# Sums of squares of a context block: sixteen matmuls replaced by a GpSimd tree and two matmuls

## The diff under test

For blocks 8 to 32, GpSimd adds the 16 chunks of squares by a tree: chunks 0 to 7 plus 8 to 15 into `fold` (float32), then 4, 2 and 1 chunk wide in place. The last sum is copied to bfloat16 (`fold_hi`), and the rest of it, sum minus that copy, is written as a second bfloat16 tile (`fold_lo`). TensorE makes two matmuls against the ones instead of 16. The Square of these blocks is queued one job earlier (behind job 4a-19 in place of 4a-18), and the next Square waits for the tree's first addition in place of the matmuls that read `xsq`. The tree's steps wait for one another by a semaphore. Blocks 0 to 7 stay as they were.

```diff
--- before.py
+++ after.py
@@ -198,12 +198,16 @@
             put(2 * a, "h0", a)
             put(2 * a + 1, "h1", a)
         for a in range(8, NP):
-            put(4 * a - 18, "sq", a)
+            put(4 * a - 19, "sq", a)
             put(4 * a - 16, "ss", a)
             put(4 * a - 16, "r", a)
             put(4 * a - 15, "h0", a)
             put(4 * a - 14, "h1", a)
 
+        fold = big[:, 0:2048].bitcast(F32).rearrange("p (k t) -> p k t", t=128)
+        fold_hi = [big[:, 2048 + i * 128:2176 + i * 128] for i in range(2)]
+        fold_lo = [big[:, 2304 + i * 128:2432 + i * 128] for i in range(2)]
+
         def slot(a):
             return a if a < 4 else a % 2
 
@@ -214,7 +218,7 @@
             return 64 if a == 28 else 128
 
         s_c0 = sem("cs0"); s_c1 = sem("cs1"); s_gq = sem("gq"); s_x = [sem(f"x{i}") for i in range(4)]; s_wk = [sem(f"wk{i}") for i in range(8)]; s_wv = [sem(f"wv{i}") for i in range(4)]
-        s_xq = sem("xq"); s_ss = sem("ssx"); s_lx = sem("lx"); s_rx = sem("rx"); s_hh = sem("hh"); s_h = sem("hT"); s_hc = sem("hc")
+        s_xq = sem("xq"); s_ss = sem("ssx"); s_lx = sem("lx"); s_rx = sem("rx"); s_hh = sem("hh"); s_h = sem("hT"); s_hc = sem("hc"); s_tr = sem("tr"); s_hl = sem("hl")
         s_K = sem("K"); s_kq = sem("kq"); s_N = sem("N"); s_ln = sem("lnk"); s_rk = sem("rk"); s_kn = sem("kn")
         s_V = sem("V"); s_ve = sem("ve"); s_z = sem("z")
         s_ks = [sem(f"ks{i}") for i in range(4)]
@@ -542,7 +546,27 @@
             for i in range(2):
                 for j in range(2):
                     pool.dma_start(out=wv[i][:, j * 8:(j + 1) * 8, :], in_=d["w_v"][i][:, j * 8:(j + 1) * 8, :]).then_inc(s_wv[2 * i + j], 16)
+            def tree(a):
+                n, b, s = cols(a), a - 8, a % 2
+                pool.wait_ge(s_xq, a + 1)
+                if b >= 1:
+                    pool.wait_ge(s_hl, b)
+                pool.tensor_tensor(out=fold[:, :, :n], in0=xsq[:, 0:8, :n], in1=xsq[:, 8:16, :n], op=ALU.add).then_inc(s_tr, 1)
+                for j, k in ((1, 4), (2, 2), (3, 1)):
+                    pool.wait_ge(s_tr, 5 * b + j)
+                    pool.tensor_tensor(out=fold[:, 0:k, :n], in0=fold[:, 0:k, :n], in1=fold[:, k:2 * k, :n], op=ALU.add).then_inc(s_tr, 1)
+                pool.wait_ge(s_tr, 5 * b + 4)
+                if b >= 2:
+                    pool.wait_ge(s_ss, a - 1)
+                pool.tensor_copy(out=fold_hi[s][:, :n], in_=fold[:, 0, :n]).then_inc(s_tr, 1)
+                pool.wait_ge(s_tr, 5 * b + 5)
+                pool.tensor_tensor(out=fold_lo[s][:, :n], in0=fold[:, 0, :n], in1=fold_hi[s][:, :n], op=ALU.subtract).then_inc(s_hl, 1)
+
+            a = 8
             for t in range(8):
+                while a < NP and a <= 4 * t + 4:
+                    tree(a)
+                    a += 1
                 pool.wait_ge(s_h, upto[t])
                 pool.tensor_copy(out=hown[:, :, t * 130:(t + 1) * 130], in_=hT[t % 2][:, :, 382:512]).then_inc(s_hc, 1)
             for h in range(8):
@@ -709,6 +733,12 @@
                 pe.wait_ge(s_xq, a + 1)
                 if a >= 1:
                     pe.wait_ge(s_lx, a)
+                if a >= 8:
+                    out = pX1[:, (a % 4) * 128:(a % 4) * 128 + n]
+                    pe.wait_ge(s_hl, a - 7)
+                    pe.matmul(out, lhsT=onesb[:, :], rhs=fold_hi[a % 2][:, :n], start=True, stop=False)
+                    pe.matmul(out, lhsT=onesb[:, :], rhs=fold_lo[a % 2][:, :n], start=False, stop=True).then_inc(s_ss, 1)
+                    return
                 for k in range(16):
                     ins = pe.matmul(pX1[:, (a % 4) * 128:(a % 4) * 128 + n], lhsT=onesb[:, :], rhs=xsq[:, k, :n], start=k == 0, stop=k == 15)
                 ins.then_inc(s_ss, 1)
@@ -946,7 +976,9 @@
                 n = cols(a)
                 if what == "sq":
                     act.wait_ge(s_x[slot(a)], x_in(a))
-                    if a >= 1:
+                    if a >= 9:
+                        act.wait_ge(s_tr, 5 * (a - 9) + 1)
+                    elif a >= 1:
                         act.wait_ge(s_ss, a)
                     act.activation(out=xsq[:, :, :n], in_=xs[slot(a)][:, :, :n], func=AF.Square).then_inc(s_xq, 1)
                 if what == "r":
```

## What the kernel has to compute

```python
def rmsnorm(x, g):
    xf = x.astype(jnp.float32)
    y = xf * lax.rsqrt(jnp.mean(xf * xf, axis=-1, keepdims=True) + EPS) * g.astype(jnp.float32)
    return y.astype(x.dtype)

def hybrid_layer(x, k_past, v_past, conv_past, g_norm1, w_in, g_q, g_k, conv_w,
                 g_attn_out, g_conv_out, w_out, g_norm2, w_gate, w_up, w_down):
    ...
    hn = rmsnorm(x, g_norm1)
    proj = hn @ w_in
    q, k, v, gb, gc, hc = jnp.split(proj, ...)
    q = rmsnorm(q.reshape(B, T, N_HEADS, HEAD_DIM), g_q)
    k = rmsnorm(k.reshape(B, T, N_HEADS, HEAD_DIM), g_k)
    ...
    o_attn = stick_breaking_blocks(q, k_all, v_all, P).reshape(B, T, ATTN_W)
    ...
    mix = jnp.concatenate([rmsnorm(o_attn, g_attn_out), rmsnorm(o_conv, g_conv_out)], axis=-1)
    x = x + mix @ w_out
    h2 = rmsnorm(x, g_norm2)
    x = x + (jax.nn.silu(h2 @ w_gate) * (h2 @ w_up)) @ w_down
    return x, k, v, new_conv
```

## The kernel as it stood

| what | us |
|---|---|
| median of three runs | 2220.54 |
| the profiled execution's own time | 2214.32 |
| its span on the slowest core | 2212.8 |
| spans of the 8 cores | 2198.1 to 2212.8 |
| TensorE busy | 2100.4 (95%) |
| VectorE busy | 951.1 (43%) |
| ScalarE busy | 819.6 (37%) |
| GpSimd busy | 352.9 (16%) |
| TensorE, stretch 100 to 460 us | 360.00 busy of 360.00 |
| GpSimd, the same stretch | 11.53 busy, 6 instructions |
| the block sums on TensorE, 100 to 460 us | 25.56 busy, 393 matmuls |

### Its profile

How to read it: one execution, slowest core, us unless ns; L and a number is a source line. 1 busy time by engine, 2 the same in 40 slices (tenths; PEclk the granted TensorE clock), 3 DMA queues, 4 the chain that set the end, 5 groups by cost and what they waited for, 6 DMA issues and landing times.

```text
span 2212.8 us, 39925 instructions; the slowest of 8 cores (2198.1 to 2212.8 us)
## 1 busy us (share of the span) xinstructions
PE 2100.4 (95%) x13665; PEld 1242.1 (56%) x13665; DVE 951.1 (43%) x2123; ACT 819.6 (37%) x1481; POOL 352.9 (16%) x474
## 2 busy tenths in 40 slices
PE   5799999999999999798999998899999999999999
PEld 3344444444666566344444445677776666666666
DVE  3344443341157878866776664433332333100000
ACT  3354554443455555477777763311111011000000
POOL 1000000000024444432222223311110000000000
PEclk9899999999999999899999999999999999999999
DMA  9743334436459797698797765987785442444551
GB/s 190 184 132 116 121 107 131 120 87 125 92 93 144 133 155 117 113 178 184 129 169 132 137 115 126 203 146 134 134 152 108 89 75 39 114 119 123 139 123 47
DMA packets 117972, 280.99 MB, mean 127 GB/s; under 512 B 16272, under 2 KB 53520, under 8 KB 111120
## 3 DMA queue, kind: packets, MB, share of 16 engines
q0 software_dynamic: 41664, 157.30, 41.4%
q1 hardware_dynamic: 76112, 121.14, 20.2%
HBM read 392.15 MB, written 43.53 MB: 197 GB/s over the span
## 4 chain that ended last, share of the span: by engine, by line
PE 82%; DMA 6%; DVE 5%; issue 3%; ACT 2%; POOL 0%; DVEq 0%; SPq 0%; ACTq 0%; POOLq 0%
PE bk L1556 10%; PE pS L1544 10%; PE bk L777 10%; PE pS L772 9%; PE pS L1574 8%; PE bk L917 8%; PE bk L1574 7%; PE bk L892 6%; PE pS L785 3%; PE pS L805 2%; DMA reg<-x_ctx 2%; DMA reg<-w_outc 1%; DMA x_keep<-reg 1%; PE bk L713 1%; PE bk L832 1%
## 5 line engine op out<-in xcount | busy, mean ns | idle before, releaser
L1544 PE MATMUL pS<-hown,big 128*128 128x288 bf16 (+1 forms) x1664 | 244.7, 300 | 0.6 <-ACT hown L1582 0.6
L1556 PE MATMUL bk<-hown,big 128*128 128x288 bf16 (+1 forms) x1664 | 244.7, 300 | 0.4 <-DMA big<-w_upc 0.4
L772 PE MATMUL pS<-mix,reg 128*128 128x512 bf16 x976 | 224.5, 382 | 4.7 <-DVE reg L1138 4.7
L777 PE MATMUL bk<-reg,mix 128*128 128x512 bf16 x1024 | 228.4, 383 | 0.0
L1544 PEld LDWEIGHTS pS<-hown,big 128*128 128x128 bf16 x1664 | 162.7, 98 | 65.8 <-issue 0.9
L1556 PEld LDWEIGHTS bk<-hown,big 128*128 128x128 bf16 x1664 | 162.7, 98 | 65.6 <-issue 0.7
L1598 ACT ACTIVATE big<-big 128x288 f32<-128x288 f32 (+1 forms) x104 | 49.0, 472 | 398.1 <-DVE big L1641 388.9
L917 PE MATMUL bk<-hown 128*128 128x512 bf16 x752 | 187.3, 381 | 0.0
L1574 PE MATMUL pS<-reg,mix 128*128 128x288 bf16 x1408 | 175.1, 286 | 0.0
L1082 ACT ACTIVATE reg<-bk 128x512 bf16<-128x512 f32 (+3 forms) x209 | 104.0, 498 | 191.3 <-PE bk L832 182.8
L1064 ACT ACTIVATE reg<-pS 128x1024 bf16<-128x1024 f32 (+3 forms) x209 | 171.2, 820 | 4.7 <-PE pS L808 3.8
(11 more groups left out here) (168 smaller groups left out, 2823.0 us busy)
## 6 DMA issues: line engine op xcount, KB each, us to landing
reg<-x_ctx SPq DMA_DIRECT2D x30, 1024.0 KB, 5.9
big<-w_gatec POOLq DMA_DIRECT2D x44, 512.0 KB, 5.9
big<-w_upc POOLq DMA_DIRECT2D x44, 512.0 KB, 8.0
mix<-w_downc POOLq DMA_DIRECT2D x16, 1408.0 KB, 10.7
reg<-w_inc POOLq DMA_DIRECT2D x32, 512.0 KB, 11.1
reg<-w_outc POOLq DMA_DIRECT2D x32, 512.0 KB, 9.5
hown<-w_upc POOLq DMA_DIRECT2D x28, 512.0 KB, 7.1
reg<-k_keep SPq DMA_DIRECT2D x48, 256.0 KB, 6.6
```

Source lines behind the costliest of these rows:

```text
L772: ins = pe.matmul(out[:, :w_], lhsT=wk[a][:, k, :], rhs=hT[t % 2][:, k, :w_] if t < 8 else hown[:, k, 1040:1104], start=k == 0, stop=k == 15)
L777: ins = pe.matmul(out[:R, :], lhsT=lhs, rhs=wv[half][:, k, :], start=k == 0, stop=k == 15)
L1544: ins = pe.matmul(pA[k % 2][:, :n], lhsT=wg[f % 3][:, kc, :], rhs=rhs, start=kc == 0, stop=kc == 15)
L1556: ins = pe.matmul(pC[k % 2][:, :n], lhsT=wu[f % 3][:, kc, :], rhs=rhs, start=kc == 0, stop=kc == 15)
```

## On the chip

Change in run time: +2.2%.

The changed kernel took 2269.97 us (median of four runs, 2266.02 to 2283.69) against 2222.61 us for the kernel before in the same rounds: a ratio of 1.0225, with an interval from 1.0173 to 1.0276. It is slower, as was forecast, but by 47 us where the forecast was 14 us over the 2220.54 us known then.

What follows compares the result with a forecast made beforehand. TensorE was taken to bound the kernel from 20 to 490 us; waits for the GpSimd chain less saved matmuls and idle gave about +0.6 us per block, +15 us over 25 blocks: 2235 us, range 2212 to 2256.

Steps and rivals of the forecast that it cites:

- the sum of its terms: Blocks 8 to 32: waits minus matmul saving and lost idle, about +0.6 us in both kinds; 25 blocks give +15 us.
- the wait beside key jobs: Among key jobs, the chain takes about 6.0 us and has 4.6 us, so TensorE waits 1.4 us.
- 0.42 us of idle time of the weight loads: Old sum among value jobs: it left TensorE idle 0.42 us, counted as already lost.
- Fourteen matmuls saved, 0.80 us per block: Block sums on TensorE: 14 of 16 matmuls go, about 0.80 us per block, 20 us in all.
- GpSimd's rate from its adds of other shapes: GpSimd's tree: adds take 2.1 ns per element and 0.18 us fixed; all six operations take 5.5 us.
- the rival that it would run at the copy's 0.92 ns per element: GpSimd adds bfloat16 squares at copy rate: tree 1.2 us shorter, key-job waits nearly vanish, about 2206 us.
- Handoffs, seven in 0.5 us: Chain from Square to sum: seven handoffs bring 5.5 us of GpSimd operations to about 6.0 us.
- The wait beside value jobs, 2.2 us: Among value jobs, the chain takes about 6.0 us and has 3.8 us, so TensorE waits 2.2 us.
- TensorE busy all the time from 20 us: First stage, 20 to 490 us: TensorE always busy, so anything added to or taken from its queue moves the end.

## Looking back

### Why the prediction had the direction right and the size wrong

The main cause of the loss: TensorE, which was busy for 338 of the 340 us from 120 to 460 us before, waits at 24 of the 25 changed blocks for a chain of six GpSimd operations (four adds, a copy, a subtraction). From the end of the Square to the sum this chain takes 6.4 to 7.1 us, where the place of the sum in the job list leaves 4.3 to 4.6 us. With the sum placed one job later and a third buffer for the blocks, the same tree costs nothing: 16 jobs with four blocks took 57.43 us, against 68.59 us as changed and 60.78 us before.

The step of the prediction that failed is the sum of its terms: the wait beside key jobs was put at 1.4 us and was 2.5 us, 0.42 us of idle time of the weight loads was taken off twice though only 0.11 us was to be gained there, and the cost of a lower clock stood at nothing.

The account of the first stage, by time per 16 jobs and four blocks, times 25/4:

| term | how measured | us in all |
|---|---|---|
| waits for the chain | 66.97 (waits filled with matmuls) - 57.43 (no waits) | +59.6 |
| lower clock after the waits | 68.59 - 66.97 | +10.1 |
| 14 matmuls fewer per block | 57.43 - 60.55 (the 16 matmuls, Square earlier) | -19.5 |
| Square queued one job earlier | 60.55 - 60.78 | -1.4 |
| sum | | +48.8 |

The terms add up to the difference of the two kernels, 68.59 - 60.78, by the way they are taken, so the sum confirms nothing; the split is what was measured. Two terms were measured in another way too: the waits filled with matmuls lasted 9.6 us per four blocks, read from their start to the sum, against 66.97 - 57.43 = 9.54; and five falls of the clock in 340 us, each 1.69 us of longer matmuls, are 1.7 us per four blocks against 1.62.

The first stage became 51.8 us longer; the remaining 3 us fit the first changed block, whose Square waited 3.25 us for its load and whose sum 5.0 us for the chain. The kernel became 47 us slower.

- **Fourteen matmuls saved, 0.80 us per block: right.** Measured 0.78 us, once nothing waited.
- **GpSimd's rate from its adds of other shapes: right.** The add of 1024 elements, on bfloat16 input, was put at 2.34 us and took 2.20 us on average, 2.12 us alone; the rival that it would run at the copy's 0.92 ns per element is out. All six operations were put at 5.5 us and took 2.20 + 1.35 + 0.79 + 0.51 + 0.33 + 0.44 = 5.6 us on average. The Trainium skill's page GPSIMD Engine Reference, section 2.1 (Instruction dispatch), says that both inputs of a two-input body share one read port, which leaves about 2.5 cycles per element; at the 1.2 GHz by which section 3.1 of that page turns cycles into time, this is an estimate of 2.1 ns. The slope between the float32 adds of 288 and 512 elements, (1261 - 788) / 224 = 2.11 ns, agrees.
- **Handoffs, seven in 0.5 us: too small.** Measured 1.1 us: 0.2 us from the Square to GpSimd, 0.8 us for five between its own operations, 0.15 us to TensorE.
- **The wait beside key jobs, 1.4 us: too small, 2.5 us.** The time left was forecast rightly (4.6 us), the chain was not: 7.1 us and not 6.0. Beside the handoffs, the six operations take 5.97 us there and not 5.5, as VectorE scales a block at the same time; alone they take 5.28 us. The prediction had no term for this. Up to 9 us of the loss come from it, an estimate from 0.69 us in every second block.
- **The wait beside value jobs, 2.2 us: right by luck.** It was 2.2 to 2.4 us, but the chain took 6.4 to 6.7 us in place of 6.0, and the time left was 4.3 us in place of 3.8. In all blocks the mean wait was 59.6 / 25 = 2.4 us and not 1.8: 15 us in all.
- **The sum: 0.42 us of idle was taken off twice.** This is the idle time that the weight loads showed ahead of the old sum among value jobs; the prediction counted it as time that TensorE loses anyway. From waits of 1.4 and 2.2 us and a saving of 0.80 us the prediction's own numbers give +0.6 among key jobs and, less 0.42, +1.0 among value jobs; it then wrote +0.6 for both. Added rightly it would have been +20 us and not +15. And the 0.42 us was worth 0.11 us: the Square moved earlier alone gained 1.4 us in the 25 blocks, and lost more than that at the first of them. The weight loads run ahead of the matmuls, which hides most of their idle time.
- **The clock was left out.** It was 1.00 from 120 to 460 us before and 0.97 after. With 40 useless matmuls in each wait it was 1.00 again, and the attention scores began 9.1 us earlier; the kernel took 2261.2 us against 2270.0 us, of which the ratios to the kernel before in the same rounds (1.0206 and 1.0225) confirm 4 us.
- **The range failed with these terms:** its top, 2256 us, allowed for waits longer by 0.8 us, but not for both longer waits and the clock.
- **Hardly a cause: the slower VectorE.** With the tree running but its result unused, 16 jobs took 60.55 us, as without it, though VectorE's scaling took 407 ns in place of 347. It cost 4 us once, at the first changed block.
- **TensorE busy all the time from 20 us: a wrong reading without effect.** Before the change it was busy for 76 of the 100 us from 20 to 120 us. In the 340 us behind them it was idle for two, and most of the changed blocks lie there.

### What to carry to other kernels

Before work moves off a saturated engine, write down the whole serial chain that now stands between producer and that engine, handoffs included, beside the time that its place in the queue leaves; if the chain is longer, the engine waits at every block. Price the chain as it runs beside the other engines' work, not alone. Here moving the consumer later took the waits away; a faster chain was not tried. Moving a consumer later also moves what its end releases, here the next load, so buffers must grow with it. And idle time of the weight loads is not idle time of the matmuls: read a period of the schedule, not the idle column.

### What the runs showed of the hardware

- With waits of 2.0 to 2.5 us every 16 to 19 us TensorE's clock fell from 2.4 to 1.2 GHz five times in 340 us, for a little over 3 us each. Behind one wait of 1.98 us, 24 matmuls took 7.03 us and not 5.34, and the granted clock of those 10 us was 0.85; with 40 matmuls without use in each wait the clock was 1.00. The Trainium skill's page TensorE: Matmul & The Clock Gate, section "A second HAM failure mode: psum-queue depth-cycling", tells of short idle times between groups of matmuls that make the clock go back and forth between its two levels; the trace agrees, with these five falls. Why only one wait in four is followed by it was not tried.
- GpSimd and VectorE slow each other: three adds 3.15 us and not 2.72, eight scalings 3.86 us and not 2.18, when they overlap. Both go on working meanwhile: the six operations of a block took 5.97 us and not 5.28. The page GPSIMD Engine Reference of the Trainium skill, section 8 (Key points), names contention with VectorE instructions that have two inputs in SBUF, as these scalings have; the trace agrees.
- A GpSimd operation that waits for the one before it starts 0.14 to 0.19 us after its end (0.43 us in some blocks), which for operations of 0.33 to 0.51 us is a third of their time again.
